# A joint convolution and state space stage loads its inputs and turn factors by pairs of groups, in five rooms

## What was changed

The scratch tensors of the state space input and output are laid out as the partitions of the joint stage hold them, so that one transfer of two rows of 1 KB per partition brings a slot's input or takes its output. To make that possible, the host permutes the state space channels of the weights, and the projection stage stores its state space rows, and the mix stage loads its own, in two transfers of 64 partitions in place of one of 128. Cosines and sines go into one tensor, interleaved by group, so that one transfer brings a slot's; GpSimd's stores of them then write runs of 1 KB, where a run was 4 KB. Inputs and turn factors have five rooms of one slot each in place of two halves of two slots, and each is loaded again once the output of the slot four ahead of it is done. The order of the first loads is new (the convolution's input ahead of the output weights). In every slot TensorE now runs the bank, then the drive two ahead, then the output. GpSimd's clearing of the second Toeplitz buffer is split with VectorE and comes after its first `e2`, and placing and turning back of tiles move one slot later. The convolution's output has one buffer in place of two.

```diff
     scratch = dict(
-        s=dram("ssm_input", [SW, T8, NK]),
+        s=dram("ssm_input", [SW // (4 * GC), P, 4, NK]),
...
-        y=dram("ssm_output", [SW, T8, NK]),
+        y=dram("ssm_output", [SW // (4 * GC), P, 4, NK]),
...
-        twc=dram("turn_cos", [P, GRP, NK]),
-        tws=dram("turn_sin", [P, GRP, NK]),
+        tw=dram("turns", [P, GRP, 2, NK]),
...
-            s_v = scratch["s"].rearrange("(c p) s k -> s p c k", p=P)
+            s_v = scratch["s"].rearrange("(c t) (s i) g k -> s t (i g) c k", t=2, i=GC)
...
                 sp.wait_ge(z_read, n * UNITS + 2)
...
+                for t in range(2):
...
                 for j in range(UNITS):
...
             sp.wait_ge(st_pair, 48 * GRP // PAIR)
...
-                for i, name in enumerate(("twc", "tws")):
-                    pool.dma_start(scratch[name].rearrange("p (u g) m -> u p g m", g=UG)[n], turn[:, i]).then_inc(turns_st, 16)
+                for i in range(2):
+                    to = scratch["tw"].rearrange("p (u g) i m -> u i p g m", g=UG)[n]
+                    pool.dma_start(to[i], turn[:, i]).then_inc(turns_st, 16)
...
         o = sb("o", [P, NB, 32])
...
-        inp = sb("inp", [P, 2, SG, NK])
...
+        RING = 5
+        inp = sb("inp", [P, RING, 2, NK])
...
-        twc, tws = sb("twc", [P, 2, SG, NK]), sb("tws", [P, 2, SG, NK])
+        tw = sb("tw", [P, RING, 2, 2, NK])
...
-        y = sb("y", [P, 2, SG, NK])
+        y = sb("y", [P, 2, 2, NK])
...
         p_y = [ps("p_y0"), ps("p_y1")]
-        in_loaded, turn_loaded, out_loaded = ([sem(f"{n}{half}") for half in range(2)]
-                                              for n in ("in_loaded", "turn_loaded", "out_loaded"))
+        in_loaded, turn_loaded = ([sem(f"{n}{i}") for i in range(RING)] for n in ("in_loaded", "turn_loaded"))
+        w_loaded, out_loaded = ([sem(f"{n}{half}") for half in range(2)] for n in ("w_loaded", "out_loaded"))
...
-            if m == 0:
+            if m == 1:
                 return 1
-            t = tile_ending(m)
+            t = tile_ending(m - 1)
             return t + 2 if t is not None and t + 2 < CT else None
-        def load_inp(engine, n, s):
-            rows = slice((T8 - 1 - s) * GC, (T8 - s) * GC)
-            s_v = scratch["s"].rearrange("(t g c) s k -> t s c g k", g=SG, c=GC)
-            engine.dma_start(inp[rows, n % 2], s_v[n][s]).then_inc(in_loaded[n % 2], 16)
-        def store_y(engine, n, s, signal):
-            y_v = scratch["y"].rearrange("(t g c) s k -> t s c g k", g=SG, c=GC)
-            engine.dma_start(y_v[n][s], y[s * GC:(s + 1) * GC, n % 2]).then_inc(signal, 16)
...
             engine.wait_ge(cleared, min(t, 1) + 1)
-            engine.wait_ge(cleared_dve, 1)
+            engine.wait_ge(cleared_dve, min(t, 1) + 1)
             wait(engine, product, (t - 1) * BANKS)
...
-            def load_in(n):
-                half = n % 2
-                wait(sp, y_done, (n - 1) * PR)
-                sp.dma_start(w12[:, half], whole("w12", n)).then_inc(in_loaded[half], 16)
-                for s in range(T8 if n else T8 // 2):
-                    load_inp(sp, n, s)
             def whole(name, n):
...
-            def load_turns(n):
-                half = n % 2
-                sp.dma_start(twc[:, half], whole("twc", n)).then_inc(turn_loaded[half], 16)
-                sp.dma_start(tws[:, half], whole("tws", n)).then_inc(turn_loaded[half], 16)
+            def load_w(n):
+                wait(sp, driven, (n - 1) * PR)
+                sp.dma_start(w12[:, n % 2], whole("w12", n)).then_inc(w_loaded[n % 2], 16)
+            def load_in(m):
+                sp.dma_start(inp[:, m % RING], scratch["s"][m // PR][:, m % PR * 2:m % PR * 2 + 2]).then_inc(in_loaded[m % RING], 16)
+            def load_turns(m):
+                sp.dma_start(tw[:, m % RING], scratch["tw"][:, 2 * m:2 * m + 2]).then_inc(turn_loaded[m % RING], 16)
...
+            load_w(0)
             load_in(0)
...
             load_toep(0)
-            load_out(0)
             load_u(0)
...
             load_turns(1)
-            load_out(1)
+            load_out(0)
+            load_w(1)
+            load_in(2)
+            load_turns(2)
+            sp.dma_start(bias[:, :], conv_b).then_inc(b_in, 16)
             load_toep(1)
             load_u(1)
-            sp.dma_start(bias[:, :], conv_b).then_inc(b_in, 16)
-            load_u(2)
-            for n in range(2, BLOCKS):
-                if n < CT:
-                    load_toep(n)
-                load_in(n)
-                load_turns(n)
-                load_out(n)
-                if n == 3:
-                    load_u(3)
-            sp.wait_ge(y_copied, SLOTS)
-            for s in range(T8 // 2):
-                store_y(sp, BLOCKS - 1, s, y_stored_sp)
-            sp.wait_ge(y_stored_sp, T8 // 2 * 16)
+            load_in(3)
+            load_turns(3)
+            load_out(1)
+            load_in(4)
+            load_turns(4)
+            for m in range(1, SLOTS):
+                p = m - 1 + RING
+                sp.wait_ge(y_done, m)
+                if p < SLOTS:
+                    load_in(p)
+                    load_turns(p)
+                if (m + 3) % PR == 0 and (m + 3) // PR < BLOCKS:
+                    load_w((m + 3) // PR)
+                if m % PR == 0 and m // PR + 1 < BLOCKS:
+                    load_out(m // PR + 1)
+                if m in (3, 6):
+                    load_toep(m // 3 + 1)
+                    load_u(m // 3 + 1)
...
                 if q == 0:
-                    pe.wait_ge(in_loaded[half], (n // 2 + 1) * 16 * IN_LOADS)
+                    pe.wait_ge(w_loaded[half], (n // 2 + 1) * 16)
+                pe.wait_ge(in_loaded[m % RING], (m // RING + 1) * 16)
                 wait(pe, b_done, m - 1)
...
                                                 w12[:, half, 2 * q + g, part * NS:part * NS + P],
-                                                inp[:, half, 2 * q + g, :], start=True, stop=True)
+                                                inp[:, m % RING, g, :], start=True, stop=True)
                 last.then_inc(driven, 1)
...
                     to = p_y[side][:, g * NK:(g + 1) * NK]
-                    nc.tensor.matmul(to, kern[:, half, 2 * q + g, :], inp[:, half, 2 * q + g, :], start=True, stop=False)
+                    nc.tensor.matmul(to, kern[:, half, 2 * q + g, :], inp[:, m % RING, g, :], start=True, stop=False)
                     nc.tensor.matmul(to, o1[:, half, 2 * q + g, :], e1[:, side, g, 0:NK], start=False, stop=False)
...
             drive_of(1)
-            out_of(0)
-            drive_of(2)
-            bank(0)
-            for m in range(1, SLOTS):
+            for m in range(SLOTS):
                 for i in banks_in[m]:
                     bank(i)
-                out_of(m)
                 if m + 2 < SLOTS:
                     drive_of(m + 2)
+                out_of(m)
...
             def states(m):
-                n, q = m // PR, m % PR
-                half, side = n % 2, m % 2
-                gs = slice(2 * q, 2 * q + 2)
-                if q == 0:
-                    dve.wait_ge(turn_loaded[half], (n // 2 + 1) * 16 * TURN_LOADS)
+                side = m % 2
+                dve.wait_ge(turn_loaded[m % RING], (m // RING + 1) * 16)
                 dve.wait_ge(driven, m + 1)
                 pair = lambda t: t[:, :].rearrange("p (g k) -> p g k", g=2)
-                V.tensor_tensor(drive[:, side], pair(p_in[2 * side]), twc[:, half, gs], ALU.mult).then_inc(a_done, 1)
-                V.tensor_tensor(b[:, :, :], pair(p_in[2 * side + 1]), tws[:, half, gs], ALU.mult).then_inc(b_done, 1)
+                V.tensor_tensor(drive[:, side], pair(p_in[2 * side]), tw[:, m % RING, :, 0], ALU.mult).then_inc(a_done, 1)
+                V.tensor_tensor(b[:, :, :], pair(p_in[2 * side + 1]), tw[:, m % RING, :, 1], ALU.mult).then_inc(b_done, 1)
...
                 states(m)
-                if m == 2:
+                if m == 1:
+                    clear_toep(V, 1, 0, FAST).then_inc(cleared_dve, 1)
+                if m == 3:
                     turn(1)
-                t = tile_ending(m - 1)
+                t = tile_ending(m - 2)
                 if t is not None:
...
             place_tile(pool, nc.gpsimd.tensor_copy, 0, POOL_PARTS, toep_pool, in_turn=True)
-            clear_toep(nc.gpsimd, 1, 0, 32).then_inc(cleared, 1)
             pool.wait_ge(e_cleared, 2)
             for m in range(SLOTS):
-                half, side, q = (m // PR) % 2, m % 2, m % PR
-                gs = slice(2 * q, 2 * q + 2)
+                side = m % 2
                 pool.wait_ge(scanned, 2 * m + 2)
                 wait(pool, y_done, m - 1)
-                nc.gpsimd.tensor_tensor(e1[:, side, :, 1:NK + 1], state[:, side], twc[:, half, gs], ALU.mult).then_inc(e_done, 1)
-                nc.gpsimd.tensor_tensor(e2[:, side, :, 1:NK + 1], state[:, side], tws[:, half, gs], ALU.mult).then_inc(e_done, 1)
```

(94 more changed lines are left out.)

## The program it belongs to

```python
h = rms_norm(x, g_mix[l]);  z = h @ w_in[l]
c_val, c_gate, s_in = z[..., :512], z[..., 512:1024], z[..., 1024:]
u = c_val * sigmoid(c_gate)
y_conv = swish(layer_norm(depthwise_causal_conv31(u) + b))
drv = einsum('bsgc,gnc->sbgn', s_in_by_group, B_bar)      # complex, 32 groups
h_t = A_bar * h_(t-1) + drv_t                             # complex, diagonal
y = real(einsum('sbgn,gcn->bsgc', h, C)) + d * s_in
y = gelu(y);  y_ssm = y * sigmoid(y @ glu_w + glu_b)
x = x + concat(rms_norm(y_conv), rms_norm(y_ssm)) @ w_out[l]
x = x + hierarchical_moe(rms_norm(x));  out = rms_norm(x)
```

## The kernel as it stood

| what | value |
|---|---|
| median of 3 runs (lowest to highest) | 1872.94 us (1869.64 to 1874.75) |
| profiled execution | 1873.66 us, span 1872.2 us |
| busy TensorE, VectorE, ScalarE, GpSimd | 1623.1, 1117.5, 825.3, 616.5 us |
| joint stage, first drive to the first load of the mix stage | 348.4 to 554.69 us |
| share of DMA engines and GB/s, 380 to 420 us | 0.54, 142 |
| share of DMA engines and GB/s, 420 to 460 us | 0.70, 189 |

### Its profile

How to read it: one execution, slowest core, us unless ns; L and a number is a source line. 1 busy time by engine, 2 the same in 40 slices (tenths; PEclk the granted TensorE clock), 3 DMA queues, 4 the chain that set the end, 5 groups by cost and what they waited for, 6 DMA issues and landing times.

```text
span 1872.2 us, 32317 instructions
## 1 busy us (share of the span) xinstructions
PE 1623.1 (87%) x11107; PEld 1488.1 (79%) x11108; DVE 1117.5 (60%) x1687; ACT 825.3 (44%) x1024; POOL 616.5 (33%) x887
## 2 busy tenths in 40 slices
PE   7999999377954999999639999999999999999970
PEld 7989999376844888788539898989899999999970
DVE  7676553353427567666446655574655888666664
ACT  3421121123425343333226555564655776656562
POOL 0776785332224225565222221212122121212120
PEclk9999999697976998989769999999999999999995
DMA  8624422756546223322357787795888999888886
GB/s 278 209 105 170 155 70 98 183 146 186 177 148 204 97 90 116 98 91 102 118 220 267 254 276 257 262 376 151 282 253 277 376 403 390 284 263 267 285 273 251
DMA packets 131076, 398.24 MB, mean 213 GB/s; under 512 B 34494, under 2 KB 69696, under 8 KB 104000
## 3 DMA queue, kind: packets, MB, share of 16 engines
q1 hardware_dynamic: 104272, 329.97, 48.8%
q0 software_dynamic: 20224, 58.87, 12.6%
q10 hardware_dynamic: 6512, 8.51, 1.5%
HBM read 311.30 MB, written 85.99 MB: 212 GB/s over the span
## 4 chain that ended last, share of the span: by engine, by line
PE 32%; issue 5%; DVE 5%; DMA 4%; ACT 2%; DVEq 2%; POOL 0%; ACTq 0%; SPq 0%; POOLq 0%
PE moe_p_y L2261 4%; PE moe_p_y L2264 4%; PE moe_p_y L2262 4%; DVE expert_lo L1726 3%; PE moe_p_g0u L2246 3%; PE moe_p_g0u L2248 3%; PE moe_p_g0u L2247 3%; PE moe_p_x L2238 2%; PE moe_p_g L2248 1%; PE moe_p_u L2248 1%; ACT expert_hi L1722 1%; PE moe_p_g L2247 1%; PE moe_p_u L2247 1%; PE moe_p_u L2246 1%; PE moe_p_g L2246 1%
## 5 line engine op out<-in xcount | busy, mean ns | idle before, releaser
L1726 DVE TENSOR_TENSOR expert_lo<-expert_raw,expert_hi 128x2048 fp32r<-128x2048 f32 x192 | 430.6, 2285 | 58.5 <-ACT expert_hi L1722 29.3
L1722 ACT CAST expert_hi<-expert_raw 128x2048 fp32r<-128x2048 f32 x192 | 362.4, 1915 | 14.9 <-PE moe_p_u L2248 7.5
L705 PE MATMUL proj_p_z<-proj_x_hi,proj_w_hi 128*128 128x256 f32 x768 | 223.5, 291 | 13.9 <-DVE proj_x_lo L553 13.9
L706 PE MATMUL proj_p_z<-proj_x_lo,proj_w_hi 128*128 128x256 f32 x768 | 219.3, 286 | 0.0
L707 PE MATMUL proj_p_z<-proj_x_hi,proj_w_lo 128*128 128x256 f32 x768 | 219.1, 285 | 0.0
L2246 PE MATMUL moe_p_g0u<-expert_hi,moe_xh 128*128 128x256 f32 x736 | 210.5, 286 | 1.5 <-DVE moe_xl L2119 1.5
L2247 PE MATMUL moe_p_g0u<-expert_hi,moe_xl 128*128 128x256 f32 x736 | 206.4, 280 | 0.0
L2248 PE MATMUL moe_p_g0u<-expert_lo,moe_xh 128*128 128x256 f32 x736 | 206.4, 280 | 0.0
L705 PEld LDWEIGHTS proj_p_z<-proj_x_hi,proj_w_hi 128*128 128x128 f32 x768 | 149.2, 194 | 20.5 <-issue 19.6
L2261 PE MATMUL moe_p_y<-expert_hi,moe_hh 128*128 128x512 f32 x368 | 153.0, 416 | 7.5 <-DVE moe_hl L2130 7.4
L2009 POOL DMA_INDIRECT residual<-moe_y,moe_ids_s x45 | 76.5, 1700 | 244.4 <-ACT moe_y L2050 238.3
(11 more groups left out here) (427 smaller groups left out, 4149.1 us busy)
## 6 DMA issues: line engine op xcount, KB each, us to landing
expert_raw<-in_experts SPq DMA_DIRECT2D x192, 1024.0 KB, 7.9
ffn_input<-mix_h SPq DMA_DIRECT2D x17, 512.0 KB, 3.9
proj_x_sb<-in_x SPq DMA_DIRECT2D x8, 1024.0 KB, 8.2
mix_x_sb<-in_x SPq DMA_DIRECT2D x16, 512.0 KB, 5.1
residual<-mix_x SPq DMA_DIRECT2D x16, 512.0 KB, 2.7
expert_raw<-residual SPq DMA_DIRECT2D x8, 1024.0 KB, 8.3
out<-expert_raw SPq DMA_DIRECT2D x16, 512.0 KB, 7.1
proj_x_raw<-in_x_turned SPq DMA_DIRECT2D x7, 1024.0 KB, 5.3
```

What stands on the lines that cost most here:

```text
L705: nc.tensor.matmul(o, whi, x_hi[:, half, c], start=start, stop=False)
L706: nc.tensor.matmul(o, whi, x_lo[:, half, c], start=False, stop=False)
L1722: self.nc.scalar.copy(self.hi[:, u], self.raw[:, u]).then_inc(self.hi_done, 1)
L1726: tensor_tensor(self.lo[:, u], self.raw[:, u], self.hi[:, u].bitcast(FP32), ALU.subtract).then_inc(self.lo_done, 1)
```

## Timing with the edit

Faster: a run takes 2.8% less time than it did.

The median fell from 1873.85 us (1869.64 to 1882.02) to 1820.68 us (1818.0 to 1829.31); the ratio is 0.9719, with a 95% interval of 0.9673 to 0.9766. The profiled execution took 1819.73 us, with a span of 1818.3 us against 1872.2.

A forecast was written before the change was run, and what follows sets the result against it. TensorE was taken to set the joint stage's pace once it runs, the DMA engines to limit its start. Start 13, gaps 17, end 3 and clock 3 sum to 36 us less: 1837 us, range 1817 to 1860.

The forecast's parts named there:

- the gaps: Joint stage, behind the first bank: half of about 34 us of gaps on TensorE goes, 17 us.
- the slot order: Joint stage's slots: the drive runs while GpSimd makes the states; part of the 17 us, not sized alone.
- The start: Start of the joint stage: the first bank comes about 13 us earlier.
- The clock: TensorE's granted clock: with steadier work it dips less, an estimated 3 us.
- The end of the stage: Before the mix stage loads: one output transfer replaces eight, an estimated 3 us less.
- The rival: GpSimd's 1 KB turn stores hold each of eight steps some 10 us more; about 1890 us; chance of slower 0.07.

The follow-up runs named there:

- run 123: Not a follow-up run: 123 is the count of matmuls TensorE has run by 380 us in the changed kernel with the old slot order.

## Review

### Why the direction was right and the reason given for the gaps was not

**Main cause.** The largest single part of the gain, about 19 us of the 47.8 by which the joint stage became shorter, comes from the output stores: one per slot in ScalarE's queue in place of eight at the end of each block of two slots. In the kernel before, ScalarE spent 3.65 to 5.91 us on issuing the eight, and only then turned the next block's output weights, for which TensorE's next output products waited. This was measured from both sides. In the changed kernel, eight stores put back lengthened the stage by 19.1 us (1846.69 us, a ratio of 0.9863 to the kernel before in place of 0.9719, with intervals that don't meet), and turning the weights ahead of those same eight stores gave all but 2.6 us back (1824.99 us, 0.9723). In the kernel before, turning the weights ahead of the stores shortened the stage by 19.3 us in the one profile; the whole kernel took 1858.25 us, 13.5 less by the medians.

**The gaps ahead of outputs.** Of the idle time of TensorE that the kernel before had behind the first bank, 21.3 us lay ahead of output products. The only reason that the prediction gave for their going was the slot order: the drive should run while GpSimd makes the states. That step failed. It counted the fewer stores only at the end of the stage, and not for what they held up at every block. With the new order alone the kernel before became slower, 1890.27 us and a ratio of 1.009, as its drives then waited 48.2 us for inputs behind the first bank; with the old order put back the changed kernel took 1823.48 us (0.9706), which can't be told from the new one. The profile names no releaser for these gaps ("issue"); it was ScalarE's queue, to be read from the copy of the weights that ends 0.1 us ahead of the end of each of the four longest. After the change 3.7 of the 21.3 us are left.

**How much of the gaps goes.** Of 34 us of gaps behind the first bank, with those for inputs and for GpSimd, half was forecast to go, 17, because the bytes stay the same and transfers should crowd. It was 33.8 - 6.9 = 26.9 us. Transfers did come closer together, 223 GB/s in place of 172 at 0.72 of the DMA engines in place of 0.64, but cost little: the 10.7 us of waits for inputs behind the first bank went, and one wait of 3.2 us for a drive's weights came. Neither early requests nor single transfers are needed by themselves: requested as late as before, in single transfers, the stage was 1.5 us longer; requested early, in eight transfers, 3.7 us longer. What both together bring, apart from the rest of the change, was not measured.

**The start.** The first bank, TensorE's first group of convolution products, was forecast 13 us earlier. Counted from the first load it came 36.2 - 18.8 = 17.5 us earlier, but its start is not a measure of time saved. In the changed kernel with the old order of the slots it comes 8.4 us later, and the stage isn't longer (163.3 us, against 166.0): by 380 us TensorE has run 123 matmuls with the old order and 119 with the new one, whose early bank runs at a granted clock of 0.53 from 360 to 370 us. So that the bank no longer waits for the first output, one of the reasons given, moved the bank and gained nothing that was measured. What the start gave the stage is TensorE's idle time up to the first bank, 13.5 + 16.2 = 29.7 us before and 17.7 after, 12.0 less. Its parts are 13.5 us of waits for inputs that became 17.7, and the 16.2 us that the first output waited for GpSimd, which went. The order isn't why they went: with the old order put back, and the first output again in front of the bank, that output waited 1.6 us. The chain through GpSimd became shorter. Before and after it is:

```profile
357.13 3.84 POOL L842 COPY cs_toep<-cs_dense 32x2048 f32<-32x2048 f32 x2 [13.53 <-DMA cs_dense<-toeplitz]
361.03 6.92 POOL L837 MEMSET cs_toep<- 128x8192 f32 x1
368.03 1.26 POOL L1036 TENSOR_TENSOR cs_e<-cs_state,cs_twc 128x512 f32<-128x512 f32 x1
```

```profile
353.40 3.84 POOL L834 COPY cs_toep<-cs_dense 32x2048 f32<-32x2048 f32 x2 [9.58 <-DMA cs_dense<-toeplitz]
357.33 1.26 POOL L1030 TENSOR_TENSOR cs_e<-cs_state,cs_tw 128x512 f32<-128x512 f32 x1
```

The tile lands 3.7 us earlier and the clearing of the second buffer is no longer in front: 3.7 + 6.92 = 10.6 of the 10.7 us by which the first turned-back state (`e1`) is earlier. After the change TensorE waits for inputs alone at the start, with the DMA engines at 0.98. No run took one of these parts away alone, so this cause of the start's gain is argued from the rows, not shown.

**The clock** was priced at 3 us. The same matmuls were busy for 139.87 in place of 147.47 us, 7.6 less, at a mean granted clock of 0.89 in place of 0.83; that the clock alone makes the difference is read from these rows, not tested. From 420 to 460 us, where the kernel before had two of the long gaps and a wait for inputs, 14.4 us together, its clock was 0.79; the changed kernel waited once there, 3.20 us, at 0.91. The end of the stage, priced at 3 us, gave 1.3 (from the last output product to the mix stage's first load 8.9 and then 7.6 us).

**The rival** forecast was that GpSimd's stores of the turn factors, in runs of 1 KB, delay each of its eight steps by 10 us. The wait of a step went from 3.51 to 4.08 us and the two issues from 1.14 to 1.56 us, and GpSimd's idle time ahead of the stage shrank from 26.18 to 18.25 us. The stage began at 341.16 us in place of 340.94, so the delay came, at under a microsecond a step, and the idle time of GpSimd took it in.

**The sum.** 36 us less was forecast, 1837 us; 53 less came, 1820.68. In the stage, 12.0 us at the start, 26.9 of gaps, 7.6 of busy time and 1.3 at the end make up the 47.8. The terms that were too small are the gaps (17 for 26.9) and the clock (3 for 7.6); the start's 13 was near in size, and the end's 3 too large. The remaining 6 us lie between the stage and the experts, in a part that took 399 to 409 us from kernel to kernel, and their cause stays open. That the total came within the forecast's 1817 to 1860 us is in part luck: its largest term was half of a sum of gaps, and for most of those gaps the reason was wrong.
